# Hybrid decoder step: mixer D's projection ahead of the pool and recurrence projections, exponentials and square root at other A tiles

## The chip, the cores and the metric

The kernel runs on one core of a Trainium2 chip. The metric is the device time of one execution in microseconds; lower is better. TensorE multiplies matrices, VectorE (DVE) does elementwise work and scans, ScalarE (ACT) activations and copies, GpSimd (POOL) elementwise work here, and SyncE (SP) issues the loads of weights.

## The reference, cut to what matters

One inference step of two layers for 256 prompt tokens and 8 x 4 sample tokens, 288 columns in all, in float32, with a model width of 1024. A layer is

```
xn = RMSNorm(x)
u  = xn @ W_in                 # columns of mixers A, B, C, D and of four branch gates
x += W_out( sum_k sigmoid(u_gate_k + b_k) * (mixer_k(u_k) @ P_k) )
x += PEER(RMSNorm(x))          # 8 heads, product keys, 16384 single-neuron experts
```

The mixers that the change touches:

```
B  (pool)        y = grouped_linear(window_mean(u) - u) * scale
C  (recurrence)  xconv = conv4(xc) + b ;  r, i = sigmoid(head_linear(xconv) + b)
                 a = exp(-8 r softplus(-lam)) ;  h_t = a_t h_{t-1} + sqrt(1 - a_t^2) (i_t xconv_t)
                 y = h * gelu(yg)
D  (conformer)   z = val * sigmoid(gate) ;  y = silu(layernorm(conv31(z) + b))
A  (short conv)  y = b_gate * conv3(c_gate * xv)
```

Outputs are the normed residual stream and the mixers' new states.

## The kernel before, in words

**Layout.** Channels lie on the 128 partitions and the 288 tokens on the free axis. A weight tile is 128 x 128 x k; "full" means k = 8. Every float32 product is made of three matmuls on parts in a reduced format: high x high, high x low, low x high (`product`, lines 570 to 572). A full tile is 8 x 3 = 24 matmuls of 288 columns.

**The ring.** Weight tiles pass through four `raw` buffers. SP loads a tile (`load`), ACT writes its high part, `w_high`, half a tile at a time (`split`, line 810), POOL writes the low part, `w_low = raw - w_high` (`low`, line 535), TensorE uses both. There are four half-tile slots of w_high and w_low, so the conversion runs at most two full tiles ahead of TensorE. Each engine has its instructions in one fixed order written out by hand, and they meet in semaphores that count tiles. `SECTIONS` gives that order of weight tiles; all counts follow from it.

**Sections of a layer, in the order before.** B (4 tiles, pool input), C (16 tiles: 8 of the recurrent input, 8 of its gate yg), S (the small projections: pool groups, and the two head-wise matrices of the recurrence, 20 products of 3 matmuls, in banks 4 to 7), D (8 tiles: d_val, d_gate), A (12 tiles, into ua), then the branches XB, XC, XA (in each a gate tile for every tile of a mixer's output product), DG and DP (branch D), OUT, and the PEER part, which is most of the time.

**ACT.** `step` (a tile's evacuation from its bank) first calls `ahead`, which converts the high part of the tile two places further on. Between the steps stand ACT's other duties: after S, in the four steps of D's first group, 8 exponentials (line 885, `aa`) and 8 tanh (line 879, `rg`), the last of which signals `lru_exp`; D's second group is evacuated with a sigmoid; after the fourth tile of A's first group ACT waits for `lru_ratio` and takes the square root of the whole `rg` (line 897), which signals `lru_root`.

**DVE.** In this order: the pool windows, the convolution of C and its split for S, a short series on 8 columns for softplus, the split of y_b (waits for the first four products of S), then on `lru_exp` three operations over 2304 columns (lines 1215 to 1219, the last signals `lru_ratio`), on D's evacuation the D product (lines 1222, 1223), the convolution of the samples and the first tap of the prompt's 31-tap convolution (lines 1100 to 1119, 1087), on `lru_root` the chain: product, the state's carry-in, the scan (line 1240), the new state, the product with yg, the split (1126, 1128), then six early taps (`early`, lines 1252, 1253; line 1089), and then the merges of XB, XC and XA with further taps between them. A merge (line 1262) multiplies a branch product in its bank with the gate and so frees the bank. The count `gates_free` starts at 2, and TensorE asks before each branch product for the merge of the chunk two places back (line 656):

```
pe.wait_ge(gates_free, 2 * g + (KC * turn + s // 2 + 1))
```

so the third product of XB needs its first merge.

Of the kernel before, what the change touches and what calls it, by code (L numbers as in the profile page):

```python
# [33 lines left out]
ALU = mybir.AluOpType  # L34
# [43 lines left out]
for _name, _w in PARAMS:  # L78
# [2 lines left out]
NPAR = _n  # L81


SECTIONS = [("B", 1, (8, 8, 8, 8)), ("C", 4, (8, 8, 8, 8)), ("S", 1, (4, 8, 4, 4)), ("D", 2, (8, 8, 8, 8)),
# [43 lines left out]
class Steps:  # L128
# [5 lines left out]
    def did(self, ins):  # L134
        ins.then_inc(self.sem, 1)
        self.n += 1
# [21 lines left out]
def build(nc, w_first, x_in, params_in, final_in, pool_first, ext_in, h0_in, w_in, w_pool, w_lru, w_ab, w_c, w_d, w_out,  # L158
          w_q, w_keys, w_u, w_v, x_keep, y_out, ext_out, h_out):
    with ExitStack() as ctx:  # L160
# [175 lines left out]
        def by_seq_all(v):  # L336
            return v[:, :, TP:T].rearrange("p c (b t) -> p c b t", b=NB)
# [108 lines left out]
        with nc.Fori(0, DEPTH) as layer:  # L446
            with nc.Block() as block:

                @block.sync
                def _(sp):  # L450
                    def load(name, g, s, src):

                        sp.wait_ge(low_done, 2 * number(name, g, s) - 2 * RING + 2)
                        width = WIDTH[name][s]
                        sp.dma_start(raw[s][:, 0:width, :], src.rearrange("p (k m) -> p k m", k=width))\
                          .then_inc(landed[s], 16)


                    sp.wait_ge(first_in, 32 * layer + 32)
                    sp.wait_ge(rest_in, 32 * layer + 32)  # L460
                    for s in range(RING):
                        nc.sync.sem_inc(landed[s], 16)

                    for m in "bcda":
                        w = NB * (PAD[m] + TS)
                        sp.dma_start(ext[m][:, :, PAD[m] + TP:PAD[m] + TP + w], ext_in[m][layer])\
                          .then_inc(ext_loaded, 16)
                    sp.dma_start(h0[:, :, :], h0_in[layer]).then_inc(ext_loaded, 16)
                    with sp.Fori(0, 4) as g:
                        for s in range(RING):  # L470
                            load("C", g, s, w_in[layer, 4 * g + (4 + s)])
                    load("S", 0, 0, w_pool[layer])
                    load("S", 0, 1, w_lru[layer, 0])
                    for half in range(2):
                        load("S", 0, 2 + half, w_lru[layer, 1, :, 512 * half:512 * half + 512])

                    with sp.Fori(0, 5) as g:
                        for s in range(RING):
                            load("D", g, s, w_in[layer, 4 * g + (20 + s)])
                    for name, w in (("XB", w_ab[layer, 1]), ("XC", w_c[layer]), ("XA", w_ab[layer, 0])):  # L480
                        with sp.Fori(0, 4) as g:
                            for s in range(0, RING, 2):
                                load(name, g, s, w_in[layer, 2 * g + (40 + KC * BRANCHES[name][0] + s // 2)])
                                load(name, g, s + 1, w[2 * g + s // 2])
                    with sp.Fori(0, 2) as g:
                        for s in range(RING):
                            load("DG", g, s, w_in[layer, 4 * g + (40 + KC * BRANCHES["DG"][0] + s)])
                    with sp.Fori(0, 2) as g:
                        for s in range(RING):
                            load("DP", g, s, w_d[layer, 4 * g + s])  # L490
                    with sp.Fori(0, 2) as g:
                        for s in range(RING):
                            load("OUT", g, s, w_out[layer, 4 * g + s])
                    with sp.Fori(0, 4) as g:
                        for s in range(RING):
                            load("WQ", g, s, w_q[layer, 4 * g + s])
                    for s in range(RING):
                        load("U0", 0, s, w_u[layer, s])
                    for s in range(RING):
                        load("KEYS", 0, s, w_keys[layer, s])  # L500
                    with sp.Fori(1, GROUPS["U"]) as g:
                        for s in range(RING):
                            load("U", g, s, w_u[layer, 4 * g + s])
                    x_group = X_KEYS // RING + 2
                    with sp.Fori(0, x_group + 1) as g:
                        for s in range(RING):
                            load("V", g, s, w_v[layer, 4 * g + s])

                    sp.wait_ge(x_saved, 16)
                    sp.wait_ge(half_done, 2 * number("V", x_group, 0))  # L510
                    sp.dma_start(x_back[:, :, :], x_keep.rearrange("p (k t) -> p k t", k=KC)).then_inc(x_loaded, 16)
                    with sp.Fori(x_group + 1, GROUPS["V"]) as g:
                        for s in range(RING):
                            load("V", g, s, w_v[layer, 4 * g + s])
                    sp.dma_start(par[:, :], params_in[layer + 1]).then_inc(par_in, 16)
                    for s in range(RING):

                        sp.wait_ge(low_done, 2 * (TOTAL - RING + s) + 2)
                        load_next(sp, layer + 1, s)

                @block.gpsimd
                def _(pool):
# [16 lines left out]
                    def full_groups(first, count):  # L539
                        with pool.Fori(0, count) as g:  # L540
                            for s in range(RING):
                                low(g + first, s)
# [6 lines left out]
                    nc.gpsimd.sem_inc(low_done, 4)  # L549
                    for s in (2, 3):  # L550
                        low(0, s)
                    full_groups(1, 4)
                    narrow_group("S", 0)
                    full_groups(FIRST["D"], 5)
                    for name in ("XB", "XC", "XA", "DG", "DP"):
                        with pool.Fori(0, GROUPS[name]) as g:
                            narrow_group(name, g)
# [6 lines left out]
                def _(pe):  # L564
# [54 lines left out]
                    with pe.Fori(0, 4) as g:  # L619
                        for s in range(RING):  # L620
                            tile("C", g, s, res[s], "x")


                    n = 0
                    for s, src in enumerate(("p_b", "xconv", "xconv", "xconv")):
# [4 lines left out]
                        for k0, wh, wl, count in halves("S", 0, s):  # L630
                            k0 += 4 * (s == 3)
                            for k in range(4):
# [5 lines left out]
                                               (high[:, k0 + k, :], low[:, k0 + k, :]), True, True)  # L638
                                n += 1
                                last.then_inc(*((extra_done, 1) if k < 3 else (half_done, count)))  # L640
                    with pe.Fori(0, 2) as g:
                        for s in range(RING):
                            tile("D", g, s, res[s], "x")
                    with pe.Fori(0, 3) as g:
                        for s in range(RING):
                            tile("A", g, s, res[s], "x")
# [155 lines left out]
                def _(act):  # L802
# [44 lines left out]
                    for g in range(2):  # L847
                        for s in range(RING):
                            step("C", 2 + g, s, yg[:, 4 * g + s, :], ACT.Gelu_apprx_tanh,
                                 following=(8, 8) if g == 0 else WIDTH["S"][:2])  # L850

                    n = 0
                    for s in range(RING):
# [26 lines left out]
                        return last  # L880

                    for s in range(RING):
                        step("D", 0, s, d_val[:, s, :])
                        for c in (2 * s, 2 * s + 1):
                            A(aa[:, c, :], rg[:, c, :], ACT.Exp, scale=lru[:, 6, c:c + 1]).then_inc(lru_a, 1)
                        if s > 0:
                            last = tanh_of(2 * s - 2)
                    last = tanh_of(CC - 2)
                    last.then_inc(lru_exp, 1)
                    for s in range(RING):  # L890
                        step("D", 1, s, d_gate[:, s, :], ACT.Sigmoid)
                    for g in range(3):
                        for s in range(RING):
                            step("A", g, s, ua[:, 4 * g + s, :], following=WIDTH["XB"][:2] if g == 2 else (8, 8))
                            if (g, s) == (0, 3):
                                act.wait_ge(lru_ratio, 1)
                                A(rg, rg, ACT.Sqrt).then_inc(lru_root, 1)

# [172 lines left out]
                def _(dve):  # L1071
# [124 lines left out]
                    for k in (13, 11, 9, 7, 5, 3, 1):  # L1196
# [14 lines left out]
                    split(y_b, "b", y_ready)  # L1211


                    dve.wait_ge(lru_exp, 1)
                    did(V.tensor_tensor(ig, ig, xconv, ALU.mult))
                    settle()
                    did(V.tensor_tensor(xconv, aa, aa, ALU.mult))
                    settle()
                    V.scalar_tensor_tensor(rg, xconv, 1.0, rg, ALU.add, ALU.mult).then_inc(lru_ratio, 1)

                    dve.wait_ge(evacuated, EVAC["D"] + 8)
                    did(V.tensor_tensor(prompt_of(ext["d"], "d"), d_val[:, :, 0:TP], d_gate[:, :, 0:TP], ALU.mult))
                    did(V.tensor_tensor(samples_of(ext["d"], "d"), by_seq_all(d_val), by_seq_all(d_gate), ALU.mult))
                    settle()
                    conv_samples("d", cd, "conv_d_b", prod_flat, bank[4])
                    d_tap = conv_tap("d", [bank[4 + c // 2 * 2][:, c % 2 * TP:(c % 2 + 1) * TP] for c in range(CA)], cd,
                                     "conv_d_b")
                    d_tap(0)

                    dve.wait_ge(lru_root, 1)  # L1230
                    did(V.tensor_tensor(ig, ig, rg, ALU.mult))
# [431 lines left out]
```

## Time and profile before

| what | value |
|---|---|
| time, median of 3 runs (lowest to highest) | 2753.41 us (2750.89 to 2754.13) |
| the profiled execution's own time | 2754.37 us |
| its span, from the first to the last instruction | 2752.4 us |
| mean granted TensorE clock (share of full speed) | 0.987 |
| PE busy | 2622.4 us, 95% |
| POOL busy | 2061.5 us, 75% |
| DVE busy | 1528.8 us, 56% |
| ACT busy | 1440.4 us, 52% |
| DMA, mean | 149 GB/s |

The table's busy times come from one profiled execution. The span leaves out 2 us at launch and end that the execution's own time holds. Matmuls are pipelined: a record lasts some 0.29 us and the next starts 0.13 us after it, so places where TensorE stands still are read from the idle times in its timeline, not from its share.

### The profile page before, as it was taken

The numbers are of one execution on the slowest core, as the hardware profiler recorded it, in microseconds if no ns is written. First come the engines' busy times: TensorE is split into PE (matmuls) and PEld (weight loads), VectorE is DVE, ScalarE is ACT, GpSimd is POOL, SyncE is SP. The second block draws the span as 40 slices with busy tenths as digits, with TensorE's granted clock in tenths as the row PEclk, the third lists the DMA queues.
The fourth block names the chain that finished last, engine by engine and source line by source line (L and its number), as shares of the span: only waits on it lengthen the run. The fifth ranks groups of instructions, "written<-read, shape, count | busy, mean of one in ns | idle before, by whom it ended". The sixth has DMA issues, their size and how long they took to land. (4 is left out here: it accounts for less than half of the span.)

```text
span 2752.4 us, 58845 instructions
## 1 busy us (share of the span) xinstructions
PE 2622.4 (95%) x19546; PEld 2595.9 (94%) x19546; DVE 1528.8 (56%) x3227; ACT 1440.4 (52%) x2969; POOL 2061.5 (75%) x1528
## 2 busy tenths in 40 slices
PE   6889989999999999999988899899999999999997
PEld 6889989999999999999888899899999999999997
DVE  4686231997377833333356862339954787333333
ACT  4655554444666554555446545444446665455553
POOL 5788667999655688888758886669986556888885
PEclk8999999999999999999989999999999999999999
DMA  4445644445433455555444455545444334555553
GB/s 160 134 134 170 163 147 150 151 154 159 138 115 115 129 163 165 183 163 166 139 141 142 130 162 154 164 138 160 152 154 132 118 115 133 165 167 179 166 166 128
DMA packets 126216, 410.66 MB, mean 149 GB/s; under 512 B 20016, under 2 KB 24496, under 8 KB 125360
## 3 DMA queue, kind: packets, MB, share of 16 engines
q1 hardware_dynamic: 120160, 403.38, 47.1%
q10 hardware_dynamic: 5968, 6.22, 1.0%
q8 instruction: 42, 0.69, 0.1%
q14 instruction: 46, 0.38, 0.0%
HBM read 403.32 MB, written 6.22 MB: 149 GB/s over the span
## 5 line engine op out<-in xcount | busy, mean ns | idle before, releaser
L535 POOL TENSOR_TENSOR w_low<-raw,w_high 128x512 fp32r<-128x512 f32 x1498 | 2044.4, 1374 | 648.7 <-ACT w_high L810 445.5
L810 ACT ACTIVATE w_high<-raw 128x512 fp32r<-128x512 f32 x1298 | 816.2, 632 | 1059.2 <-PE bank L572 1047.6
L570 PE MATMUL bank<-xn_high,w_high 128*128 128x288 f32 x3456 | 1049.4, 304 | 89.5 <-POOL w_low L535 58.8
L571 PE MATMUL bank<-xn_low,w_high 128*128 128x288 f32 x3456 | 1027.8, 297 | 0.0
L572 PE MATMUL bank<-xn_high,w_low 128*128 128x288 f32 x3456 | 1023.9, 296 | 0.0
L570 PEld LDWEIGHTS bank<-xn_high,w_high 128*128 128x128 f32 x3456 | 656.6, 190 | 103.1 <-POOL w_low L535 67.8
L572 PEld LDWEIGHTS bank<-xn_high,w_low 128*128 128x128 f32 x3456 | 658.3, 190 | 0.0
L571 PEld LDWEIGHTS bank<-xn_low,w_high 128*128 128x128 f32 x3456 | 657.8, 190 | 0.2
L570 PE MATMUL bank<-c_hi,w_high 128*128 128x288 f32 x2048 | 604.5, 295 | 4.7 <-DVE c_lo L1525 4.7
L572 PE MATMUL bank<-c_hi,w_low 128*128 128x288 f32 x2048 | 604.2, 295 | 0.0
L571 PE MATMUL bank<-c_lo,w_high 128*128 128x288 f32 x2048 | 603.6, 295 | 0.0
L1525 DVE TENSOR_TENSOR c_lo<-acts,c_hi 128x288 fp32r<-128x288 f32 x256 | 307.3, 1202 | 488.8 <-ACT c_hi L1034 488.8
L570 PEld LDWEIGHTS bank<-c_hi,w_high 128*128 128x128 f32 x2048 | 384.8, 188 | 5.4 <-DVE c_lo L1525 5.2
L571 PEld LDWEIGHTS bank<-c_lo,w_high 128*128 128x128 f32 x2048 | 384.7, 188 | 0.2
L572 PEld LDWEIGHTS bank<-c_hi,w_low 128*128 128x128 f32 x2048 | 384.7, 188 | 0.0
L749 PE MATMUL bank<-one,one 128*128 128x128 f32 x1152 | 152.0, 275 | 0.0
L749 PEld LDWEIGHTS bank<-one,one 128*128 128x128 f32 x1152 | 142.4, 191 | 0.2
L1017 ACT ACTIVATE w_high<-raw 128x512 fp32r<-128x512 f32 x192 | 120.6, 628 | 31.2 <-PE bank L572 28.3
L1496 DVE TENSOR_TENSOR acts<-acts,bank 128x304 f32<-128x304 f32 (+11 forms) x144 | 80.8, 561 | 94.2 <-PE bank L749 93.7
L1034 ACT ACTIVATE c_hi<-acts 128x288 fp32r (+1 forms) x256 | 108.9, 428 | 0.0
L995 ACT ACTIVATE one<-one,selT 128x128 f32<-128x128 f32 x288 | 100.1, 395 | 15.6 <-DVE one L1480 6.9
L1485 DVE TENSOR_SCALAR one<-bank,selT 128x128 f32<-128x128 f32 x288 | 103.7, 401 | 0.0
(233 smaller groups left out, 2433.9 us busy)
## 6 DMA issues: line engine op xcount, KB each, us to landing
raw<-w_u SPq DMA_DIRECT2D x256, 512.0 KB, 3.5
raw<-w_v SPq DMA_DIRECT2D x256, 512.0 KB, 3.5
raw<-w_in_t SPq DMA_DIRECT2D x136, 512.0 KB, 3.5
raw<-w_q SPq DMA_DIRECT2D x32, 512.0 KB, 3.5
raw<-w_ab SPq DMA_DIRECT2D x32, 256.0 KB, 3.1
raw<-w_c SPq DMA_DIRECT2D x16, 512.0 KB, 3.6
raw<-w_out_t SPq DMA_DIRECT2D x16, 512.0 KB, 3.7
raw<-w_first SPq DMA_DIRECT2D x12, 512.0 KB, 3.6
```

The costliest lines, as they stand in the source:

```text
L535: nc.gpsimd.tensor_tensor(w_low[slot][:, :, :], raw[s][:, 4 * half:4 * half + 4, :], w_high[slot][:, :, :].bitcast(F32), ALU.subtract)\
L570: nc.tensor.matmul(out, high, m_high, start=start, stop=False)
L571: nc.tensor.matmul(out, high, m_low, start=False, stop=False)
L572: return nc.tensor.matmul(out, low, m_high, start=False, stop=stop)
L749: last = nc.tensor.matmul(bank[4 + b][:, t * P:(t + 1) * P], one1[b][:, t, :], one2[b][:, t, :], start=True, stop=True)
L810: A(w_high[2 * (s % 2) + half][:, :, :], raw[s][:, 4 * half:4 * half + 4, :], ACT.Copy)\
L995: last = A(one2[k % 2][:, t, :], one2[k % 2][:, t, :], ACT.Identity, scale=selT[:, 2, c:c + 1])
L1017: A(w_high[2 * (s % 2) + half][:, :, :], raw[s2][:, 4 * half:4 * half + 4, :], ACT.Copy)\
L1034: A(c_high[:, slot, :], acts[:, i, :], ACT.Copy).then_inc(c_high_out, 1)
L1485: V.tensor_scalar(one2[b][:, t, :], hot_iota, selT[:, 1, c:c + 1], selT[:, 2, c:c + 1], ALU.is_equal, ALU.mult)
L1496: V.tensor_tensor(a, a, bank[4 + k % 2][:, :].rearrange("p (t i) -> p i t", t=4)[:, 0:j, :], ALU.mult).then_inc(spread_out, 1)
L1525: V.tensor_tensor(c_low[:, slot, :], acts[:, n, :], c_high[:, slot, :].bitcast(F32), ALU.subtract)\
```

## The change: what it does

Section D goes ahead of section S in all four orders (tiles, SP's loads, POOL's low parts, TensorE), and in ACT's steps. The exponentials and tanh move from D's first group to A's first group. The square root moves from behind A's fourth tile to behind A's twelfth and last. On DVE the D product, the samples' convolution and the first tap go ahead of the three operations behind `lru_exp`; since they use banks 4 to 7 and a buffer of S's operands, they wait for all 20 products of S to be evacuated. ACT waits for `pooled` ahead of D's evacuation, since d_gate lies over the pool's windows.

```diff
-SECTIONS = [("B", 1, (8, 8, 8, 8)), ("C", 4, (8, 8, 8, 8)), ("S", 1, (4, 8, 4, 4)), ("D", 2, (8, 8, 8, 8)),
+SECTIONS = [("B", 1, (8, 8, 8, 8)), ("C", 4, (8, 8, 8, 8)), ("D", 2, (8, 8, 8, 8)), ("S", 1, (4, 8, 4, 4)),
...
@@ SP
+                    with sp.Fori(0, 2) as g:
+                        for s in range(RING):
+                            load("D", g, s, w_in[layer, 4 * g + (20 + s)])
                     load("S", 0, 0, w_pool[layer])
                     load("S", 0, 1, w_lru[layer, 0])
                     for half in range(2):
                         load("S", 0, 2 + half, w_lru[layer, 1, :, 512 * half:512 * half + 512])
 
-                    with sp.Fori(0, 5) as g:
-                        for s in range(RING):
-                            load("D", g, s, w_in[layer, 4 * g + (20 + s)])
+                    with sp.Fori(0, 3) as g:
+                        for s in range(RING):
+                            load("A", g, s, w_in[layer, 4 * g + (28 + s)])
@@ POOL
-                    full_groups(1, 4)
+                    full_groups(1, 6)
                     narrow_group("S", 0)
-                    full_groups(FIRST["D"], 5)
+                    full_groups(FIRST["A"], 3)
@@ TensorE: the loop over D's tiles goes from behind S to ahead of it
@@ ACT
                             step("C", 2 + g, s, yg[:, 4 * g + s, :], ACT.Gelu_apprx_tanh,
-                                 following=(8, 8) if g == 0 else WIDTH["S"][:2])
+                                 following=(8, 8))
+
+                    act.wait_ge(pooled, 1)
+                    for s in range(RING):
+                        step("D", 0, s, d_val[:, s, :])
+                    for s in range(RING):
+                        step("D", 1, s, d_gate[:, s, :], ACT.Sigmoid, following=WIDTH["S"][:2])
...
                     for s in range(RING):
-                        step("D", 0, s, d_val[:, s, :])
+                        step("A", 0, s, ua[:, s, :])
                         for c in (2 * s, 2 * s + 1):
                             A(aa[:, c, :], rg[:, c, :], ACT.Exp, scale=lru[:, 6, c:c + 1]).then_inc(lru_a, 1)
                         if s > 0:
                             last = tanh_of(2 * s - 2)
                     last = tanh_of(CC - 2)
                     last.then_inc(lru_exp, 1)
-                    for s in range(RING):
-                        step("D", 1, s, d_gate[:, s, :], ACT.Sigmoid)
-                    for g in range(3):
+                    for g in range(1, 3):
                         for s in range(RING):
                             step("A", g, s, ua[:, 4 * g + s, :], following=WIDTH["XB"][:2] if g == 2 else (8, 8))
-                            if (g, s) == (0, 3):
+                            if (g, s) == (2, 3):
                                 act.wait_ge(lru_ratio, 1)
                                 A(rg, rg, ACT.Sqrt).then_inc(lru_root, 1)
@@ DVE
-                    dve.wait_ge(lru_exp, 1)
-                    did(V.tensor_tensor(ig, ig, xconv, ALU.mult))
-                    settle()
-                    did(V.tensor_tensor(xconv, aa, aa, ALU.mult))
-                    settle()
-                    V.scalar_tensor_tensor(rg, xconv, 1.0, rg, ALU.add, ALU.mult).then_inc(lru_ratio, 1)
-
                     dve.wait_ge(evacuated, EVAC["D"] + 8)
                     did(V.tensor_tensor(prompt_of(ext["d"], "d"), d_val[:, :, 0:TP], d_gate[:, :, 0:TP], ALU.mult))
                     did(V.tensor_tensor(samples_of(ext["d"], "d"), by_seq_all(d_val), by_seq_all(d_gate), ALU.mult))
                     settle()
+                    dve.wait_ge(extra_out, 20)
                     conv_samples("d", cd, "conv_d_b", prod_flat, bank[4])
                     d_tap = conv_tap("d", [bank[4 + c // 2 * 2][:, c % 2 * TP:(c % 2 + 1) * TP] for c in range(CA)], cd,
                                      "conv_d_b")
                     d_tap(0)
+
+                    dve.wait_ge(lru_exp, 1)
+                    did(V.tensor_tensor(ig, ig, xconv, ALU.mult))
+                    settle()
+                    did(V.tensor_tensor(xconv, aa, aa, ALU.mult))
+                    settle()
+                    V.scalar_tensor_tensor(rg, xconv, 1.0, rg, ALU.add, ALU.mult).then_inc(lru_ratio, 1)
```

## Rows read from the trace of the kernel before

**Rows 1.** The page's first part: engine, busy us (share of span) x instructions.

```profile
PE 2622.4 (95%) x19546; PEld 2595.9 (94%) x19546; DVE 1528.8 (56%) x3227; ACT 1440.4 (52%) x2969; POOL 2061.5 (75%) x1528
```

**Rows 2.** Waits of TensorE over the span: releaser, us in total, times, longest.

```profile
PE bank L570 <- POOL w_low L535: 66.0, 48, 5.2
```

**Rows 3.** TensorE's timeline: start, us, line, operation, count, [idle before <- releaser].

```profile
96.14 0.29 PE L570 MATMUL bank<-pb_high,w_high 128*128 128x288 f32 x1
...
101.31 0.37 PE L570 MATMUL bank<-xc_high,w_high 128*128 128x288 f32 x1 [1.68 <-ACT rg L865]
...
108.59 0.40 PE L570 MATMUL bank<-xn_high,w_high 128*128 128x288 f32 x1 [0.50 <-POOL w_low L535]
...
129.05 0.40 PE L570 MATMUL bank<-xn_high,w_high 128*128 128x288 f32 x1 [1.00 <-POOL w_low L535]
...
132.59 0.40 PE L570 MATMUL bank<-xn_high,w_high 128*128 128x288 f32 x1 [1.68 <-POOL w_low L535]
...
168.94 0.40 PE L570 MATMUL bank<-xn_high,w_high 128*128 128x288 f32 x1 [3.31 <-POOL w_low L535]
...
187.80 0.30 PE L570 MATMUL bank<-xn_high,w_high 128*128 128x288 f32 x1
...
200.84 0.29 PE L570 MATMUL bank<-yb_high,w_high 128*128 128x288 f32 x1
...
1562.29 0.29 PE L570 MATMUL bank<-yb_high,w_high 128*128 128x288 f32 x1
```

**Rows 4.** Stretches: from:to length, PE busy (x matmuls), PEclk, DMA share, GB/s.

```profile
61.70:66.90 5.20, 5.13 (x21) 0.50 0.38 107
67.00:96.00 29.00, 29.00 (x219) 1.00 0.44 138
...
160.00:181.00 21.00, 14.93 (x93) 0.92 0.24 76
```

**Rows 5.** ACT's timeline, between 99 and 189 us.

```profile
99.37 1.28 ACT L865 ACT_TABLE_LOAD   x1
...
123.47 1.81 ACT L879 ACTIVATE rg<-rg,lru 128x288 f32<-128x288 f32 x4
...
152.97 0.39 ACT L824 ACTIVATE ua<-bank 128x288 f32<-128x288 f32 x1
...
154.67 2.13 ACT L897 ACTIVATE rg<-rg 128x2304 f32<-128x2304 f32 x1
...
188.00 0.41 ACT L824 ACTIVATE ua<-bank 128x288 f32<-128x288 f32 x1 [0.88 <-PE bank L572]
```

**Rows 6.** DVE's timeline, between 125 and 228 us.

```profile
125.31 2.56 DVE L1215 TENSOR_TENSOR ig<-ig,xconv 128x2304 f32<-128x2304 f32 x1 [17.91 <-ACT rg L879]
...
131.45 3.50 DVE L1219 SCALAR_TENSOR_TENSOR rg<-xconv,rg 128x2304 f32<-128x2304 f32 x1
140.59 1.56 DVE L1222 TENSOR_TENSOR ext_d<-d_val,d_gate 128x1024 f32<-128x1024 f32 x1 [5.64 <-ACT d_gate L824]
...
154.26 1.89 DVE L1087 TENSOR_SCALAR bank<-ext_d,par 128x256 f32<-128x256 f32 x4
156.83 2.56 DVE L1231 TENSOR_TENSOR ig<-ig,rg 128x2304 f32<-128x2304 f32 x1 [0.68 <-ACT rg L897]
...
187.65 1.67 DVE L1089 SCALAR_TENSOR_TENSOR bank<-ext_d,par,bank 128x256 f32<-128x256 f32 x4 [0.18 <-DVE bank L1089]
193.78 0.46 DVE L1262 TENSOR_TENSOR acc<-bank,gates 128x288 f32<-128x288 f32 x1 [4.46 <-ACT gates L824]
...
226.83 0.45 DVE L1262 TENSOR_TENSOR acc<-bank,gates 128x288 f32<-128x288 f32 x1
```

**Rows 7.** POOL's line 535, 56 to 200 us (ns min/median/max), and two of its instructions.

```profile
L535 POOL TENSOR_TENSOR w_low<-raw,w_high x74: 1260/1295/5905, 60.4 to 199.1; 128x512 fp32r<-128x512 f32 x74
...
132.50 3.58 POOL L535 TENSOR_TENSOR w_low<-raw,w_high 128x512 fp32r<-128x512 f32 x1
...
162.98 5.91 POOL L535 TENSOR_TENSOR w_low<-raw,w_high 128x512 fp32r<-128x512 f32 x1
```

More of the change, by code:

```diff
@@ L621, in _ @@
                             tile("C", g, s, res[s], "x")
+                    with pe.Fori(0, 2) as g:
+                        for s in range(RING):
+                            tile("D", g, s, res[s], "x")
                     n = 0
@@ L640, in _ @@
                                 last.then_inc(*((extra_done, 1) if k < 3 else (half_done, count)))
-                    with pe.Fori(0, 2) as g:
-                        for s in range(RING):
-                            tile("D", g, s, res[s], "x")
                     with pe.Fori(0, 3) as g:
@@ L1211, in _ @@
                     split(y_b, "b", y_ready)
+                    dve.wait_ge(evacuated, EVAC["D"] + 8)
+                    did(V.tensor_tensor(prompt_of(ext["d"], "d"), d_val[:, :, 0:TP], d_gate[:, :, 0:TP], ALU.mult))
+                    did(V.tensor_tensor(samples_of(ext["d"], "d"), by_seq_all(d_val), by_seq_all(d_gate), ALU.mult))
+                    settle()
+                    dve.wait_ge(extra_out, 20)
+                    conv_samples("d", cd, "conv_d_b", prod_flat, bank[4])
+                    d_tap = conv_tap("d", [bank[4 + c // 2 * 2][:, c % 2 * TP:(c % 2 + 1) * TP] for c in range(CA)], cd,
+                                     "conv_d_b")
+                    d_tap(0)
                     dve.wait_ge(lru_exp, 1)
@@ L1219, in _ @@
                     V.scalar_tensor_tensor(rg, xconv, 1.0, rg, ALU.add, ALU.mult).then_inc(lru_ratio, 1)
-                    dve.wait_ge(evacuated, EVAC["D"] + 8)
-                    did(V.tensor_tensor(prompt_of(ext["d"], "d"), d_val[:, :, 0:TP], d_gate[:, :, 0:TP], ALU.mult))
-                    did(V.tensor_tensor(samples_of(ext["d"], "d"), by_seq_all(d_val), by_seq_all(d_gate), ALU.mult))
-                    settle()
[L1225 to L1228, printed above, removed]
                     dve.wait_ge(lru_root, 1)
```

## The prediction

> **What bounds the kernel now.** I read the shares of the page first: TensorE is busy for 95% of the span and no other engine for more than 75% [rows 1], so the time is TensorE's work plus the places where it stands still, and an edit is worth what it does to those. Next the waits of TensorE: the largest sum is 66.0 us over 48 waits for POOL's w_low [rows 2]. Then TensorE's own timeline of the stretch that the diff touches, in the first of the two layers [rows 3]. S begins at 96.14 us, D at 108.59, XB at 187.80 after the last A tile. Between them stand ten waits, of which five are shown: 1.68, 1.50 (at 106.23) and 0.50 in S and at its end, 1.00, 1.68 and 1.68 (at 136.13) in D, 1.78 (at 160.57), 3.31, 0.51 (at 176.16) and 1.68 (at 179.70) in A. The second layer repeats them 1361.45 us later, as the first product of XB's third chunk does: 200.84 and 1562.29 [rows 3]. Everything below is worked for one layer and doubled.
>
> What lies behind the waits is read from DVE and POOL together. POOL's w_low, 1.295 us in the median of 74, takes 3.58 and 5.91 us where it starts beside a DVE operation that reads two large SBUF tiles [rows 7, 6]: the 3.58 beside rg, the last operation before lru_ratio, the 5.91 beside the scan. TensorE uses up one w_low each 1.6 us (12 matmuls, 219 of them take 29.00 us [rows 4], 0.133 each), with four in the ring. So the 1.00, 1.68 and 1.68 belong to the three DVE operations before lru_ratio, and those in A to the chain behind the square root: ig, scan, rg, split. The first wait in S is for ACT's rg [rows 3], and the table load at 99.37 [rows 5] stands in front of the rg sigmoids.
>
> One more thing has to be read, and it decides the case: how late DVE is at XB. The root ends at 156.80 [rows 5], the chain starts at 156.83, the last of the six early D taps ends at 187.65 + 1.67 = 189.32, and the first merge waits 4.46 us and runs at 193.78 [rows 6]. TensorE needs that merge at the product of XB's third chunk, since gates_free starts at 2 and line 656 asks for 3. It comes there at 200.84, and the merge ended at 194.24: DVE has 6.6 us in hand, 11.1 with the 4.46.
>
> **The change part by part.**
>
> *D ahead of S (TensorE, SP's loads, POOL's low parts, ACT's steps).* The same 8 tiles, loads and conversions, in another order; C and D are both full tiles, so TensorE goes from C to D without a change of pace: 96.14 + 8 x 3.19 (24 matmuls of 0.133) = 121.7. DVE's xconv split, which ends with S's start before, is then done 20 us ahead of use. No load moves past a longer one on SP's queue: four S loads and eight D loads change places. What could be lost is POOL's pace beside that split, in D's first tiles: 0 to 1 us, I take 0, since no wait shows there before.
>
> *One table load fewer.* D's gate sigmoids now run before S, so the load at 99.37 [rows 5] is not needed there, nor is another one for the gate after the exponentials. S and its end took 108.59 - 96.14 = 12.45 us; the load stands in ACT's line, so S becomes 12.45 - 1.28 = 11.2, with 10.2 and 12.45 as bounds (all three waits halved; nothing gained). A starts at 121.7 + 11.2 = 132.9. The Trainium skill ("ScalarE: Activation LUTs", What ACT_TABLE_LOAD costs) puts a switch at 2.66 us, of which 1.28 is the load and the rest a drain, and asks for calls grouped by set. The load is 1.28 in the row, and ACT's next operation follows within 0.02 us of it, so no drain shows here; by the page S would gain 1.4 us more per layer and the total would be about 2.8 us lower.
>
> *Exponentials and tanh with A's first group.* The same 16 operations in the same places between full tiles; before, D's first group shows no wait under them. Cost 0, bounds -1 and +1. lru_exp comes 16.7 us after the group's start (108.59 to the last tanh's end, 123.47 + 1.81 [rows 5]), so at 149.6, and the three operations before lru_ratio (9.6 us, from 125.31 to 134.95 [rows 6]) fall into A's second group instead of D's: 1.00 + 1.68 + 1.68 of waits, and some 0.25 of slow restart each, 5.1 us. Bounds 0 and 6.
>
> *D product, samples' convolution and first tap ahead of these.* DVE sits idle for 17.91 us before lru_exp now [rows 6]. It gets the D product when S's y_b is out, the rest when S is evacuated, about 133. All of it took from 140.59 to the first tap's end at 154.26 + 1.89 = 156.15, 15.6 us [rows 6], so even if it all began at 133 it would end at 149, no later than lru_exp at 149.6. Nobody waits for them. Cost 0; if that cover failed, lru_ratio would be late, and it has until the end of A.
>
> *A without the chain.* With the root behind the last tile, the chain's 1.78, 3.31, 0.51 and 1.68 and the half clock behind the 3.31 leave A. A's 12 tiles then take 38.3 + 5.1 and XB begins at 132.9 + 38.3 + 5.1 = 176.3, where it began at 187.80: 11.5 us gained so far.
>
> *The square root with the last A tile: the added wait.* Behind `lru_root` DVE has in program order the chain, the six early taps, and then the merges for which XB waits. Before, the last steps from a tile's evacuation to the root's end took 152.97 to 156.80 = 3.83 us, and the last A evacuation started 0.20 us behind TensorE's last tile (187.80, 188.00) [rows 3, 5]. So the chain starts at 176.3 + 0.20 + 3.83 + 0.03 = 180.4. Chain and taps took 189.32 - 156.83 = 32.5 us. What is their price here? From below: seven of the chain's operations are stretched by POOL's turn (2304 elements take 2.56 at 156.83 and 3.50 at 131.45 [rows 6], 0.94 each), so 32.5 - 6.6 = 25.9 with a silent POOL. From above 32.5. POOL still has eight halves to convert before TensorE stops at the third chunk, so most of the seven stay; I take 32.0. The first merge ends at 180.4 + 32.0 + 0.46 = 212.9, and only then does TensorE run the product that it ran at 200.84: 12.0 us late, having stood since about 176.3 + 13.0 = 189.3 or somewhat later.
>
> *Cold restart.* After the 5.20 us wait before 61.77 the granted clock was 0.50, the 1.2 GHz level, to 66.90: 21 matmuls in 5.2 us, where at 1.00 they take 2.8, so 2.4 lost [rows 4]; after the 3.31 the mean of 0.92 over 21 us [rows 4] is 3.4 us of half clock, 1.7 lost. A stop of over 15 us will restart cold: 1.5 to 2.4, I take 1.9. XB's later chunks are not limited by DVE: from the first merge to the eighth (193.78 to 226.83 [rows 6]) it took 33.0 us for seven, with 4.4 idle, 4.1 each, against 4.79 of TensorE per chunk. In XC TensorE takes 48 matmuls, 6.4 us, per merge, and DVE two taps and two operations on acc, 2 x 1.84 + 2 x 0.46 = 4.6, so DVE has caught up there and nothing later is late; but what TensorE stood still is not given back.
>
> **The sum.** 12.0 + 1.9 = 13.9 us per layer, 27.8 for two. The profiled execution took 2754.4 us (span 2752.4), 1.0 over the median of the runs, 2753.4. 2754.4 + 27.8 - 1.0 = 2781.2.
>
> **The rivals.**
>
> *A: the port relief decides.* Where DVE's chain no longer runs beside A, POOL keeps up, XB starts early, and the merges come in time. For it: 7.3 us of A's waits and the cold stretch do go. Against it: to be no later than 200.84 with a restart at speed, root, chain, taps and merge must fit between 176.3 and 200.84, so the chain and taps in 24.5 - 4.1 - 0.5 = 19.9 us, and they took 32.5, or 25.9 with a silent POOL. If they fitted, TensorE would reach that product at 189.3, 11.5 earlier per layer: 2730. The Trainium skill has the same relief as a rule ("SBUF — State Buffer", Who interferes with whom: a VectorE operation with two SBUF inputs and a GpSimd one that reads SBUF exclude each other for a whole instruction). The 3.58 and 5.91 us agree; the rule speaks for the change in A, and says nothing of the merges.
>
> *B: the chain runs alone.* POOL stands as TensorE does, and chain and taps take 25.9: 6.1 less than my term, so 7.8 per layer, 2769. Against it: POOL's last conversions before the stop are held up by the same scan, and so still lie beside it.
>
> *C: little lost.* B, and in addition no waits from the three operations before lru_ratio (5.1 less): 2.7 per layer, 2758.8, hardly to be told from no change.
>
> *D: more lost.* S gains nothing (+1.3), the clock takes 2.4 (+0.5), a few small waits at D's first tiles and in XB where POOL refills (+2): 17.7 per layer, 2789. The change would not do the part that it says for S.
>
> **How the numbers follow.** My forecast (2776 to 2786) 0.58, B 0.17, D 0.15, C 0.06, A 0.04. A measurement can tell 0.2%, 5.5 us: faster is below 2747.9, slower above 2758.9. A alone is faster: 0.04. C lies at the edge and is split: 0.03 same, the rest to slower; with some doubt in A's size, same 0.04, slower 0.92. The range runs from a little below B, 2766, to a little above D, 2790.
>
> **What would show it.** On TensorE's timeline after: D's first tile right behind C's last, S 11 us long, no wait of 3.31 in A, XB's first tile at about 176; one wait of some 12 to 24 us at an XB product with yb_high, put down to DVE's acc or DVE's bank (or split with a wait for POOL shortly before), and half clock behind it. On ACT's, the square root behind the last ua and about 3.8 us to its end; on DVE's, a long idle time before ig<-ig,rg and a first merge some 33 us after it. It would be wrong if the first merge came within 20 us of the root, if the waits in A were still there, or if XB's later chunks had waits of their own for DVE.

## The result, and the profile after

| | before | after |
|---|---|---|
| median of 4 runs | 2753.8 us | 2783.1 us |
| lowest to highest | 2750.9 to 2755.9 | 2780.5 to 2785.8 |
| span of the profiled execution | 2752.4 us | 2782.1 us |

The ratio is 1.0107, 95% interval 1.009 to 1.0125: slower by about 29 us. The forecast was 2781, with 2766 to 2790 as its range.

The first part of the page after, as [rows 1]: TensorE's busy time has grown by 6.3 us, its share has fallen, and POOL's work is the same number of instructions in less time.

```profile
PE 2628.7 (94%) x19546; PEld 2603.6 (94%) x19546; DVE 1541.4 (55%) x3227; ACT 1438.8 (52%) x2967; POOL 2053.9 (74%) x1528
```

The waits of TensorE after (releaser, us in total, times, longest), as [rows 2]: the sum for POOL's w_low has fallen by 8.8 us, and a releaser has come in that was not there, DVE's acc, once in each layer.

```profile
PE bank L573 <- POOL w_low L538: 57.2, 46, 4.9
PE bank L573 <- DVE acc L1270: 34.8, 2, 17.4
```

TensorE's timeline after, as [rows 3]; lines are numbered by the changed kernel, where 573 is what 570 was:

```profile
120.73 0.29 PE L573 MATMUL bank<-pb_high,w_high 128*128 128x288 f32 x1
...
129.09 0.40 PE L573 MATMUL bank<-xc_high,w_high 128*128 128x288 f32 x1 [1.20 <-POOL w_low L538]
131.11 0.40 PE L573 MATMUL bank<-xn_high,w_high 128*128 128x288 f32 x1 [0.16 <-POOL w_low L538]
...
151.57 0.40 PE L573 MATMUL bank<-xn_high,w_high 128*128 128x288 f32 x1 [1.00 <-POOL w_low L538]
155.11 0.40 PE L573 MATMUL bank<-xn_high,w_high 128*128 128x288 f32 x1 [1.68 <-POOL w_low L538]
158.65 0.40 PE L573 MATMUL bank<-xn_high,w_high 128*128 128x288 f32 x1 [1.67 <-POOL w_low L538]
177.95 0.29 PE L573 MATMUL bank<-yb_high,w_high 128*128 128x288 f32 x1
182.57 0.61 PE L573 MATMUL bank<-xn_high,w_high 128*128 128x288 f32 x1 [2.87 <-POOL w_low L538]
190.95 0.40 PE L573 MATMUL bank<-xn_high,w_high 128*128 128x288 f32 x1 [0.62 <-POOL w_low L538]
211.79 0.60 PE L573 MATMUL bank<-yb_high,w_high 128*128 128x288 f32 x1 [17.38 <-DVE acc L1270]
242.73 0.29 PE L573 MATMUL bank<-yc_high,w_high 128*128 128x288 f32 x1
...
1590.73 0.60 PE L573 MATMUL bank<-yb_high,w_high 128*128 128x288 f32 x1 [17.38 <-DVE acc L1270]
1621.68 0.29 PE L573 MATMUL bank<-yc_high,w_high 128*128 128x288 f32 x1
```

S begins at 120.73 behind D and lasts 10.4 us, to the first A tile at 131.11. A has the three waits from the operations before lru_ratio and no others. XB begins one gate tile ahead of its first product, 177.95 - 3.2 = 174.8. Two of the waits for POOL that left A are now in XB, 2.87 and 0.62 us. XB's third product, the one that line 656 guards (659 in the changed kernel; called the guarded product below), waits 17.38 us for the first merge. The last landmark is the first product of XC; its row before is this one:

```profile
229.81 0.29 PE L570 MATMUL bank<-yc_high,w_high 128*128 128x288 f32 x1
```

From S's start to there: 229.81 - 96.14 = 133.67 before, of which D's work was 25.52 (8 x 3.19), so 108.15; after, 242.73 - 120.73 = 122.00 in the first layer and 121.99 in the second (its S starts at 1499.69). That is 13.85 us per layer, 27.7 of the 29.7 by which the spans differ. This stretch, without D's work, is used below for every experiment.

ACT's and DVE's timelines after, as [rows 5] and [rows 6]:

```profile
174.94 0.41 ACT L827 ACTIVATE ua<-bank 128x288 f32<-128x288 f32 x1 [0.88 <-PE bank L575]
175.38 1.28 ACT L904 ACT_TABLE_LOAD   x1
176.67 2.13 ACT L904 ACTIVATE rg<-rg 128x2304 f32<-128x2304 f32 x1
178.82 1.28 ACT L813 ACT_TABLE_LOAD   x1
```

```profile
142.65 1.89 DVE L1094 TENSOR_SCALAR bank<-ext_d,par 128x256 f32<-128x256 f32 x4
147.83 2.56 DVE L1232 TENSOR_TENSOR ig<-ig,xconv 128x2304 f32<-128x2304 f32 x1 [3.30 <-ACT rg L888]
150.42 3.51 DVE L1234 TENSOR_TENSOR xconv<-aa 128x2304 f32<-128x2304 f32 x1
153.97 3.50 DVE L1236 SCALAR_TENSOR_TENSOR rg<-xconv,rg 128x2304 f32<-128x2304 f32 x1
178.83 2.56 DVE L1239 TENSOR_TENSOR ig<-ig,rg 128x2304 f32<-128x2304 f32 x1 [21.36 <-ACT rg L904]
...
209.63 1.66 DVE L1096 SCALAR_TENSOR_TENSOR bank<-ext_d,par,bank 128x256 f32<-128x256 f32 x4 [0.18 <-DVE bank L1096]
211.20 0.45 DVE L1270 TENSOR_TENSOR acc<-bank,gates 128x288 f32<-128x288 f32 x1
```

DVE is idle for 21.36 us, waits for the root until 178.80, and has chain and taps in front of it when TensorE is already in XB. The first merge follows the last tap without a gap, and TensorE starts 0.14 us behind the merge's end. Stretches after (as [rows 4]) show the restart: 17 matmuls at 0.50 granted clock behind the wait, where the next 200 run at 0.133 us each.

```profile
211.70:216.00 4.30, 4.21 (x17) 0.50 0.00 0
216.10:242.70 26.60, 26.60 (x200) 1.00 0.48 149
```

### The profile page after: what moved, and what is told of

Same layout as the page of the kernel before. It is cut to its first block and busy times, and to the rows that moved or that the text cites. A ratio compares the mean times of both kernels' runs of the same rounds, so it can differ in the third digit from the quotient of the medians.

```text
span 2782.1 us, 58847 instructions
## 1 busy us (share of the span) xinstructions
PE 2628.7 (94%) x19546; PEld 2603.6 (94%) x19546; DVE 1541.4 (55%) x3227; ACT 1438.8 (52%) x2967; POOL 2053.9 (74%) x1528
```

## Experiments

Each ran beside the kernel before on the same chip. The stretch is that from S's start to XC's first product in the first layer, less 25.52 us where D lies in it. The second layer's is the same within 0.2 us but for e1 (0.7 longer), e3 (0.8 shorter), e6 (0.7 longer) and e9 (3.0 longer).

| run | edit | median us | ratio to before (95%) | stretch us |
|---|---|---|---|---|
| before | | 2753.8 | | 108.15 |
| after | the change | 2783.1 | 1.0107 (1.009 to 1.0125) | 122.00 |
| e1 | before + late root only | 2785.4 | 1.0115 (1.0095 to 1.0135) | 124.27 |
| e2 | after, root behind A's 7th tile | 2746.8 | 0.9976 (0.9967 to 0.9986) | 104.61 |
| e3 | after, DVE's old order | 2783.9 | 1.0114 (1.0097 to 1.013) | 123.32 |
| e4 | after, early taps before the root | 2759.1 | 1.0025 (1.0015 to 1.0035) | 111.63 |
| e5 | e4, root behind A's 9th tile | 2750.0 | 0.9992 (0.9982 to 1.0002) | 106.10 |
| e6 | after, three operations in pieces | 2774.9 | 1.0084 (1.0067 to 1.0101) | 117.84 |
| e8 | after, two more table loads in S | 2790.6 | 1.0143 (1.0125 to 1.0161) | 125.79 |
| e9 | after, TensorE kept busy | 2781.0 | 1.0095 (1.0078 to 1.0111) | 119.89 |
| v1 | pieces, root behind the 11th, taps in XC | 2747.0 | 0.9962 (0.9948 to 0.9975) | 104.19 |
| v2 | v1, scan in pieces, root behind the 10th | 2746.1 | 0.9966 (0.9952 to 0.9979) | 104.56 |
| v3 | e2, taps in XC | 2749.0 | 0.9978 (0.9968 to 0.9987) | 104.82 |

**e1_root_alone.** In the kernel before, one line:

```diff
-                            if (g, s) == (0, 3):
+                            if (g, s) == (2, 3):
```

> The kernel before, with one edit alone: the square root behind the twelfth A tile instead of the fourth. My theory (the loss is the square root's new place: DVE's chain and six early taps, 32.4 us from the root, stand between it and XB's first merge): A loses its four waits and the half clock, 9.8 us, so XB starts at 187.8 - 9.8 = 178.0; the root ends 4.06 us later, the first merge 32.4 + 0.46 behind that, 214.9; TensorE runs its third XB product 14.1 us later than before and restarts cold, 2.0 lost: 16.1 per layer, about 2786 us, with one wait for DVE's acc of some 15 to 18 us in each layer. Rival (the loss comes from D ahead of S or from DVE's new order, and the root's place is harmless or a gain): no such wait, and 2734 to 2754 us.

Measured 2785.4, as expected; the stretch grew by 16.1 us. The timelines of DVE and of TensorE in this run:

```profile
181.21 2.56 DVE L1231 TENSOR_TENSOR ig<-ig,rg 128x2304 f32<-128x2304 f32 x1 [25.74 <-ACT rg L897]
...
213.57 0.45 DVE L1262 TENSOR_TENSOR acc<-bank,gates 128x288 f32<-128x288 f32 x1
```

```profile
214.16 0.60 PE L570 MATMUL bank<-yb_high,w_high 128*128 128x288 f32 x1 [15.90 <-DVE acc L1262]
```

213.57 - 181.21 = 32.36 us stand between the root and the first merge. One moved line makes the whole loss. The rest of the change is worth 2.2 us per layer to the good: counted from S's start, without D's work, the guarded product comes at 93.2 us here and at 91.0 or 91.1 after, in both layers. (The stretch of the second layer is longer by another 0.8 us, all of it behind the guarded product.)

**e2_root_early.** In the changed kernel `(2, 3)` becomes `(1, 2)`.

> The changed kernel, with the square root behind A's seventh tile (group 1, tile 2), as soon as lru_ratio is there. My theory: no wait for acc, since the root ends at about 161.4, the first merge at 194.3, and XB's third product is not asked for before 197.6 (XB starts at 174.8 plus 9.8 of port waits that come back into A); 3.2 us per layer faster than the kernel before, and some of it lost because POOL has no time to refill the ring between the three operations before lru_ratio and the chain: 2747 to 2752 us. Rival (D ahead of S is itself the loss): still 2775 or more.

Measured 2746.8, faster than the kernel before by 0.24% (0.14 to 0.33). No wait for acc: the first merge runs at 195.11 and the guarded product at 196.85. The chain's waits are back in A (0.66, 3.30, 0.49 and 1.69 us):

```profile
166.47 0.40 PE L573 MATMUL bank<-xn_high,w_high 128*128 128x288 f32 x1 [0.66 <-POOL w_low L538]
...
174.83 0.61 PE L573 MATMUL bank<-xn_high,w_high 128*128 128x288 f32 x1 [3.30 <-POOL w_low L538]
```

The 1.78 us that stood at 160.57 before is only 0.66 here, so the loss that I expected from an unfilled ring did not come. The rest of the change, D ahead of S with the table load that this saves, is a gain and not a loss; no run has D ahead of S without the saved load.

**e3_dve_order.** The three operations up to lru_ratio go back ahead of the D product on DVE (the last part of the diff undone).

> The changed kernel, with DVE's old order: the three operations up to lru_ratio first, then the D product, the samples' convolution and the first tap. My theory (that part of the change is worth nothing while the root waits for A's last tile: DVE has 21 us of idle time ahead of it either way): no change against the changed kernel, 2783 us, the first merge at the same distance, 32.4 us, behind the root. Rival (the D product ahead of S's end costs S its pace, since it shares the port with POOL there, or gains by taking it out of A): 1 to 2 us per layer, 2779 or 2787.

Measured 2783.9, no change against 2783.1. The distance of the first merge from the chain's first operation (178.87) is 32.3 us, as after:

```profile
211.20 0.45 DVE L1270 TENSOR_TENSOR acc<-bank,gates 128x288 f32<-128x288 f32 x1
```

The merge runs at the same time as after, but S began 0.6 us earlier here (120.15), so counted from S's start the guarded product comes 0.6 us later, in both layers. 0.37 of it is a wait for POOL that stands in neither layer of after, while DVE runs the D product:

```profile
160.28 0.40 PE L573 MATMUL bank<-xn_high,w_high 128*128 128x288 f32 x1 [0.37 <-POOL w_low L538]
```

So DVE's new order looks worth about half a us per layer, which the medians can't tell from nothing.

**e4_taps_first.** The early taps fill DVE's idle time:

```diff
+                    steps.loop(early, d_more, CA)
                     dve.wait_ge(lru_root, 1)
...
                     split(rg, "c", y_ready)
-                    steps.loop(early, d_more, CA)
+                    dve.wait_ge(y_ready, 2)
```

> The changed kernel, with the six early D taps ahead of DVE's wait for the root, where DVE is idle for 21 us; between the chain and the first merge DVE waits for its own last split instead. My theory: the first merge ends 11 us earlier, at about 200.7, TensorE still waits some 6 us for acc (it comes there at 194.4) and restarts at half clock for 1.5 to 2 us: about 2757 us, and the early taps were 11 us of each layer's wait. Rival (the wait for acc is not the merges' place in DVE's order but something that TensorE or ACT brings along, such as the gates' evacuation): unchanged at 2783.

Measured 2759.1 (about 2757 was expected); 10.4 us of the 13.9 per layer are gone, as the wait for acc shrinks to 6.71 us:

```profile
202.33 0.60 PE L573 MATMUL bank<-yb_high,w_high 128*128 128x288 f32 x1 [6.71 <-DVE acc L1272]
```

**e5_taps_root.** As e4, with `(2, 0)`.

> As the last one, and the square root behind A's ninth tile (group 2, tile 0). My theory: root at about 169.7, chain of 21.4 us to 191.4, the first merge at 191.9; XB starts at 174.8 and its third product comes 13.0 plus 9.8 us of port waits later, 197.6, so no wait for acc: 3.2 us per layer faster than the kernel before, about 2747 us. Rival: the port waits of the chain are dearer beside the end of A and the start of XB, where ACT has table loads of 1.28 us, than in the middle of A: 2753 or more.

Measured 2750.0; the ratio's interval holds 1, so no difference from the kernel before is shown. The wait for acc is gone, but the stretch is 2.05 us shorter than before and not 3.2. The chain's waits are 1.78, 3.31, 0.49 and 1.68 here, against e2's 0.66, 3.30, 0.49 and 1.69: 1.1 us of the 1.5 between the two. Why the first one is shorter in e2 was not followed up.

**e6_ratio_pieces.** The three operations of 2304 columns become twelve of 576:

```diff
-                    did(V.tensor_tensor(ig, ig, xconv, ALU.mult))
+                    for q in quarters:
+                        did(V.tensor_tensor(ig[:, q, :], ig[:, q, :], xconv[:, q, :], ALU.mult))
```

and likewise the other two.

> The changed kernel, with each of the three operations up to lru_ratio cut into four of 576 columns. My theory (POOL gets one conversion between two DVE operations, whatever their length, so TensorE waits because each of the three holds POOL for 2.5 to 3.5 us): the conversions beside them take 2.1 to 2.4 us instead of 3.58, the three waits of 1.00, 1.68 and 1.68 shrink to 1 to 2 us together, DVE takes some 20 us instead of 9.6, which its idle time hides, and all later work shifts 3.5 us ahead: about 2776 us. Rival (what counts is the bytes that DVE moves over the shared port, not the length of its holds): the same waits in sum, 4.4 us or more, 2783 us or later.

Measured 2774.9, and the stretch 4.2 us shorter than after (3.5 in the second layer). POOL's w_low in that part of A, after and in this run (ns, min/median/max):

```profile
L538 POOL TENSOR_TENSOR w_low<-raw,w_high x6: 1277/2210/3577, 145.8 to 159.8; 128x512 fp32r<-128x512 f32 x6
```

```profile
L538 POOL TENSOR_TENSOR w_low<-raw,w_high x13: 1294/1807/1822, 145.5 to 167.1; 128x512 fp32r<-128x512 f32 x13
...
149.40 1.82 POOL L538 TENSOR_TENSOR w_low<-raw,w_high 128x512 fp32r<-128x512 f32 x1
151.19 1.80 POOL L538 TENSOR_TENSOR w_low<-raw,w_high 128x512 fp32r<-128x512 f32 x1
```

One conversion per 1.77 us, against 3.5 with the long operations and 1.6 wanted by TensorE: no wait over 0.4 us is left there. DVE works on the same columns, takes 20.2 us for them instead of 9.6, and TensorE stands still less. So what costs here is how long one DVE operation holds up POOL, and not the amount that DVE moves.

**e8_two_loads.** Ahead of S's rg sigmoids:

```diff
+                        if s == 1:
+                            A(lru[:, 0, :], lru[:, 0, :], ACT.Gelu_apprx_tanh)
```

> The changed kernel, with a Gelu on 8 columns of a dead row put into ACT's work ahead of S's rg sigmoids, so that two table loads come back into S. My theory (S goes at ACT's pace and a load costs the 1.28 us that it shows and no more): S grows by 2 x 1.28 + 0.2 = 2.8 us, everything behind it shifts by as much, 2783 + 5.6 = 2789 us. Rival (a switch costs 2.66 us, as the Trainium skill's page ScalarE: Activation LUTs has it): 5.5 us per layer, 2794. Second rival (TensorE has slack in S): less than 2786.

Measured 2790.6, between the two; the stretch grew by 3.8 us, not 2.8 and not 5.5. ACT's own records carry no drain, the load takes 1.28 and the next operation follows in 0.02 us:

```profile
124.24 1.28 ACT L864 ACT_TABLE_LOAD   x1
125.53 0.21 ACT L864 ACTIVATE lru<-lru 128x8 f32<-128x8 f32 x1
125.75 1.28 ACT L876 ACT_TABLE_LOAD   x1
127.04 0.50 ACT L876 ACTIVATE rg<-bank,par 128x288 f32<-128x288 f32 x1
```

The rest is TensorE's: it waits 3.19 us for rg (0.26 after), and the stretches before and behind the end of the wait show that the clock is halved for 3.3 us. ACT's eight rg sigmoids then wait for TensorE's S products (0.22 us before each of the last three) and take 4.4 us instead of 3.3.

```profile
120.90:127.40 6.50, 3.60 (x26) 1.00 0.43 142
127.50:130.80 3.30, 3.11 (x13) 0.50 0.37 142
```

So a table load is worth its 1.28 us here, and more where the wait that it makes brings the clock down.

**e9_kept_warm.** Ahead of the guarded product, into a spent bank:

```diff
+                    for _ in range(110):
+                        nc.tensor.matmul(res[0], xh[:, 0, 0:P], xh[:, 0, :], start=True, stop=True)
                     pe.wait_ge(gates_free, 3)
```

> The changed kernel, with 110 matmuls of 288 columns into a spent bank, 14.7 us, in the place where TensorE waits for the first merge (17.4 us idle); XB's first two groups are written out for it. My theory (the wait's length is DVE's, and the 2.0 us behind it are the half clock after the stop): the product still starts where it did, some 11 us later than before the change, but at full clock, 2.0 us less per layer: 2779 us. Rival (XB after the wait is slower because DVE or POOL lags, not for the clock): 2783 us, unchanged.

Measured 2781.0, half of what I expected. From the guarded product to XC's first took 242.73 - 211.79 = 30.9 us after; here 28.9 in the first layer (241.53 - 212.65) and 29.0 in the second (1619.85 - 1590.89), so the 2.0 us behind the wait were the clock's in both. The clock in the first layer, from the guarded product on:

```profile
212.60:241.70 29.10, 29.10 (x218) 1.00 0.47 145
```

In the second layer some of the extra matmuls ran at half clock (28 of them took 5.5 us), and they lasted beyond the first merge, by about 2.9 us, which took back more than the warm restart gave. The traced execution is the slowest of the four (2784.8): its stretch is 2.1 us shorter than after in the first layer and 0.9 longer in the second. That the same thing took the missing half of the gain in the others is likely and not shown.

**v1_taps_late** joins the findings: the operations up to lru_ratio in pieces as in e6, the root at `(2, 2)`, no early taps, and in XC

```diff
-                            merge("XC", g, s, [j, j + 1])
+                            merge("XC", g, s, [j, j + 1, j + 2])
```

> The changed kernel with three edits: the operations up to lru_ratio in four pieces each, the square root behind A's eleventh tile (group 2, tile 2), and no early D taps ahead of the merges: six of XC's merges take three taps instead of two. My theory: XB starts at 170.7, the root ends at about 172.0, the chain of 21.4 us and the first merge at 193.9; TensorE comes to XB's third product at about 190, waits some 4 us and is half as fast for 1.5 to 2 us after it: 6.9 less 1.9 us per layer ahead of the kernel before, about 2743 us. Rival (XC has no room for a third tap beside each merge): waits for acc in XC and 2750 us or more.

Measured 2747.0 beside 2753.6 for the kernel before on that chip, ratio 0.9962: this and v2 have the lowest ratios of the study. But about 2743 was expected, so some 4 us of the 10 are missing. The wait for acc is there as expected, and XC has room for the third tap, without a wait for acc of its own:

```profile
194.33 0.53 PE L573 MATMUL bank<-yb_high,w_high 128*128 128x288 f32 x1 [3.49 <-DVE acc L1273]
```

The stretch is 4.0 us shorter than before, where I had 5.0. Of the 6.9 us that I had for the guarded product, 1.0 was no gain: it is the earlier start of the whole first layer in the profile after, which I had counted in. From S's start it comes 5.6 us earlier than before, and the half clock behind its wait takes 1.6 of them. The medians give 3.3 us per layer; the 0.7 between this and the stretch was not followed up.

**v2_scan_pieces** cuts the scan as well, at channel borders, where its factor is 0, with the root at `(2, 1)`.

> As the last one, with the scan in four pieces as well and the square root one tile earlier (group 2, tile 1), where ACT waits for lru_ratio. My theory (what a DVE operation costs TensorE is the length of its hold on POOL, but here DVE's own end decides): the longest conversion falls from 4 to 6 us to under 2, the chain grows by some 3.6 us to 25, the first merge comes at about 197, so the pieces lose what they save: 2745 to 2749 us. Rival (the port waits and the half clock behind them are the larger part): 2740 or less.

2746.1: not to be told from v1 (0.9966, 0.9952 to 0.9979), as expected, but not for the sizes that I gave. From the root to the first merge DVE took 23.9 us (170.94 to 194.88) against 21.7 in v1, so the pieces cost 2.2 us and not 3.6; and the longest conversion was still 3.58 us, since the chain's other long operations were not cut.

**v3_root_taps_late** is e2 with the early taps in XC.

> The changed kernel with the square root behind A's seventh tile (as in the run that was faster than the kernel before) and the six early taps in XC's merges. My theory: there the first merge was in time already, so its coming 11 us earlier gives nothing: 2747 us, the same as without the late taps, within 2 us. Rival (taps in front of the merges cost time even where TensorE does not wait for acc, or late taps do): off by more than 4 us either way.

2749.0, ratio 0.9978 against e2's 0.9976: moving the taps gives nothing where the first merge was in time, although that merge now comes at 190.09 instead of 195.11. So tap work in front of the merges costs only through the wait, as the theory says. e2, v1, v2 and v3 all beat both kernels of this document by their intervals; among them the intervals overlap.

## Why the prediction was right

Step by step, for the first layer:

- **D ahead of S.** Forecast 25.5 us from C's end at an even pace, with 0 to 1 lost. S began at 120.73, no wait in D. Right. (All positions are 1.0 us earlier than forecast. The difference stands ahead of the changed part: the product behind the long wait for POOL near 60 us started at 60.84, and at 61.77 before.)
- **One table load fewer.** Forecast S 11.2 us, within 10.2 to 12.45; it took 10.4. The load went, and the wait for ACT's rg fell from 1.68 to 0.26, by 1.4; and the waits for POOL at S's end shrank too: 1.20 and 0.16 where [rows 3] and the prediction had 1.50 and 0.50. The gain was 2.1 us and not 1.28, nearly all of e1's 2.2 for all but the root. This term was too small by 0.8. Why POOL's part came with it was not followed up.
- **Exponentials in A, the three operations before lru_ratio.** Forecast 5.1 us of waits and restarts; A took 174.8 - 131.1 = 43.7 with 38.3 of work, 5.4. The waits are the same to 0.01 us (1.00, 1.68, 1.67).
- **D product ahead.** Forecast as worth 0; e3 puts it back and changes nothing that the medians show, about half a us per layer in the trace. It ended at 144.5, 3.3 us ahead of lru_exp.
- **The root behind the last tile.** Forecast XB's start + 4.06 for the chain's start; 178.83 - 174.8 = 4.0. Forecast 32.0 for chain and taps; 211.20 - 178.83 = 32.4. I had taken half a us off for a POOL that has little left to do; it still had eight conversions to do between 180.82 and the chain's end, and the chain's long operations took what they took before (scan 5.77, product 3.65, split 2.31 and 3.50), so rival B (25.9) was wrong.
- **The guarded product.** Forecast 12.0 us later than at 200.84. It was 11.0 later on an execution that was 1.0 ahead, so 11.9 counted from S's start. The wait itself was over-long in the forecast: TensorE was to stand from about 189.3 or somewhat later, and stood from 194.4, since XB had the waits of 2.87 and 0.62 for POOL and a half clock behind the first (0.50 from 182.5 to 187.0). They cost nothing, as they lie ahead of a wait whose end DVE sets; rival D had counted such waits as a loss.
- **Cold restart.** Forecast 1.9; 30.94 against 28.97 from there to XC, 2.0. e9 shows that it is the clock.
- **Catching up.** Forecast: nothing is late behind the third chunk. XB ran from 216.1 with 200 matmuls in 26.6 us, and no other wait for acc exists in the span.

The sum of 13.9 per layer was met to 0.1 us in both layers. The mechanism is right; that the sum fits so closely is in part luck, since S gained 0.8 more than forecast while A (0.3) and the chain with its taps (0.4) took more. The 2.0 us that the spans differ by beyond it lie outside the changed part, and no term of the prediction has them. At the wait for POOL in DG of the first layer, which was 1.76 us at full clock, the records after show

```profile
341.31 0.40 PE L573 MATMUL bank<-xn_high,w_high 128*128 128x288 f32 x1 [2.11 <-POOL w_low L538]
```

```profile
342.00:345.70 3.70, 3.70 (x18) 0.54 1.05 226
```

and the second layer's DG has the half clock in both kernels. Four differences add up to the rest: -0.9 ahead of the first layer's S, +1.8 from XC to here, +1.9 between this DG and the second layer's S, -0.7 behind the second layer's XC.

Of the rivals, A (the port relief decides) had its first half right: A lost 7.3 us of waits and the half clock, though 3.5 of them came back in XB. e2 shows what keeping the root in A costs, the same waits again, and that it is the cheaper place all the same. No run shows the root's new place with the wait at XB alone taken away: the banks that the merges free are really in use.

## What to carry to other kernels

When a signal is moved later, count what stands behind its wait in the waiting engine's program order, not only what needs its value: here 32.4 us of chain and taps stood between the root and the first merge. Counted from S's start the root came 22.9 us later. DVE had 11.1 us in hand, its own 4.46 of idle time and 6.6 ahead of TensorE, and XB's merges, which need nothing of the root, were late by the rest. Relief at one place (waits for POOL in A) is not gained as long as the same work comes back in front of something that the bounding engine asks for. And where the long operations of one engine hold another up, as DVE's hold POOL here, cut them if the first engine has time, so that the other gets its turn as often as the bound engine needs it (e6). Where it has no time, as DVE has none in the scan, the pieces gave nothing that could be told (v2).

## What the runs showed of the hardware that was not expected

- A ScalarE table load costs the 1.28 us of its record and the next operation starts 0.02 us behind it (e8, after). The Trainium skill ("ScalarE: Activation LUTs", What ACT_TABLE_LOAD costs) adds a drain of about 1.38 us to a switch; no such time shows here.
- A wait of 3.19 us in S turned the granted clock to 0.50 (1.2 GHz) for 3.3 us (e8), where waits of 1.0, 1.7 and 1.7 us one after the other in the changed kernel (151.57 to 158.65) left it at 1.00. Two identical layers of one execution can differ in this: e9's extra matmuls ran at full clock in the first (1.00 from 198.0 to 212.5) and in part at half clock in the second (0.68 from 1574.7 to 1580.0).
- Twelve DVE operations of 576 columns let POOL convert once per 1.77 us, three of 2304 once per 3.5 us (e6), at twice the time on DVE, 20.2 us against 9.6.
